# Hybrid encoder layer on eight cores: another order of set-up operators, other counts for the weight casts, and two pooling groups of blocks 0 and 1 on GpSimd

## The chip, the cores and the metric

The kernel runs on the 8 cores of one Trainium2 chip. Each core computes one sequence of the batch by itself; nothing is exchanged between cores. The time is in device microseconds (us) of the slowest core. Short names: PE is TensorE, DVE VectorE, ACT ScalarE, POOL GpSimd, SP the queue that issues most transfers.

## What is computed

One layer over x of shape (8, 4096, 1024), with D_FF 2816. Half of the mixed width (512) goes through a complex diagonal state-space recurrence of 32 groups, half through causal means over windows of 2, 4, 8 and 16 positions, 128 channels for each window:

```python
h = h + 0.5 * swiglu(rmsnorm(h, ffn1_norm), ffn1_w1, ffn1_w3, ffn1_w2)
z = rmsnorm(h, mix_norm) @ w_in
y_ssm = s5_mixer(z[..., :512], ...)        # B, diagonal recurrence over time, C, gelu, sigmoid gate
# pool_mixer, group gi with window w in (2, 4, 8, 16):
win_sum = csum[t] - csum[t - w]
outs.append(win_sum / minimum(t + 1, w) - v[:, :, gi])
y_pool = einsum(pooled, w_pool) * pool_scale
h = h + concat(rmsnorm(y_ssm, g1), rmsnorm(y_pool, g2)) @ w_out
h = h + 0.5 * swiglu(rmsnorm(h, ffn2_norm), ffn2_w1, ffn2_w3, ffn2_w2)
gate = sigmoid(rmsnorm(h, ple_gate_norm) @ w_ple_gate)
h = h + gate * rmsnorm(p @ w_ple_proj, ple_norm)
return rmsnorm(h, final_norm)
```

## The kernel before

A core walks over its sequence in 8 blocks of 512 positions. Channels stand on the 128 partitions and positions along the free axis. The spine of the program is a row of feed-forward passes, `ffn(w, f)` for block w and feed-forward f. They run in the order (0,1), (1,1), (2,1), (0,2), (3,1), (1,2), (4,1) and so on; below they are called pass 0, pass 1, pass 2, pass 3. Each pass has 22 up steps (two products of 8 matmuls, gate and value, of 512 columns) and 8 down steps (22 matmuls each). Every engine walks the same 30 steps. In an up step ACT makes the silu, DVE multiplies it with the second product into `hid`; TensorE may start up step m only when `hid` of step m-2 is written, since two pairs of banks alternate.

All other work is written by hand into those steps: each engine has a generator (`prologue`, `front_back`, `front`, `back`) that is advanced once ahead of every step by `next(side, None)`, and a `yield` ends what is done ahead of that step. So the place of the `yield`s sets on every engine in which step an operation stands, and an engine that waits in its side work does its share of the step only afterwards.

- Pass 0 carries `prologue()`: from the state-space parameters DVE builds powers of the transition (`pw`), the maps `Pr`, `Pi`, `Qr`, `Qni`, the table `Etab` (doubling, length L to 2L), and scales the maps; TensorE transposes the maps (tiles `PT`, read out by ACT into bf16 `PT`) and forms products of them (tiles `R`, masked by DVE into `RTt`). The counter `pro_dve` reaches 4 when `Pr` and `Pi` are there and 5 when they are scaled. These tiles use three psum banks in turn (`bank(key)`, freed by `m_free`).
- The weights lie in HBM as float32. Those of pass 0, and `win_ssm` and `win_pool`, come "direct": SP stages halves of a block into one of three stage buffers, and ACT casts each half into a weight slot (`cast(b, h)`, one half per step, two in a step from step 20 on) and writes the block to a bf16 scratch in HBM. All later passes load from scratch into four slots (`load`, the load of block n waits until block n-4 is used). The remaining weights are cast by transfers of the POOL queue, HBM to HBM (`casts_behind`): each waits for a count of feed-forward products, `f_full`. The count is 52 per pass: two per up step, one per down step, so 60 is in the fourth up step of pass 1.
- Pass 1 carries `front_back(0)`, pass 2 `front_back(1)`: the mixing of blocks 0 and 1, with the projection (tiles Z, P), the recurrence on DVE (`scan_in`, `scan`, `scan_out`, which sets `scan_done`), the state-space output (`ssm_out`, gelu), the pooling sums (`pool_sums`, ahead of up steps 13 to 16 on DVE, one group each), and the pooling product (`pool_out`, ahead of up step 17 on TensorE, which waits for `pool_ready`). POOL makes squares of the next x block in pass 1 (`x_squares(2)`), whose ring of loads SP refills (`ring`: the second round of four waits for the squares of the first).
- Pass 3 carries `front(0)` and so on: from there two passes repeat per block, and the change leaves their text as it is.

Of the kernel before, what the change touches and what calls it, by code (L numbers as in the profile page):

```python
# [47 lines left out]
def build_program(n_win=NWIN):  # L48
# [101 lines left out]
    number(*[("PT", g) for g in range(32)])  # L150
# [58 lines left out]
    with ExitStack() as st:  # L209
# [52 lines left out]
        t_mid, t_end = ([R[:, a:a + 528].rearrange("p (s c) -> p s c", s=8) for a in (0, 528)] for R in (R1, R2))  # L262
        vp4 = vpool[:].rearrange("p a (s c) -> p a s c", s=8)
# [77 lines left out]
        pool_ready = sem("pool_ready")  # L341
        g_sq = sem("g_sq")
# [62 lines left out]
        def tensor_program(pe):  # L405
# [206 lines left out]
            def chunk_state(w, q4):  # L612
                if q4 == 0:
                    if w == 0:
                        pe.wait_ge(rt_ready, 32)
                        for g in (29, 30, 31):
                            pe.wait_ge(*freed(("PT", g)))
# [40 lines left out]
            def prologue():  # L658

                for _ in range(10):  # L660
                    yield

                sum_x(1)
                yield
                yield

                pe.wait_ge(pro_dve, 4)
                for g in range(32):
                    gp = g % 16
                    hs = slice((g // 16) * 64, (g // 16) * 64 + 64)  # L670
                    key = ("PT", g)
                    begin(key)
                    pe.transpose(bank(key)[:, 0:64], Pr[hs, gp, :], ident[hs, hs])
                    pe.transpose(bank(key)[:, 64:128], Pi[hs, gp, :], ident[hs, hs]).then_inc(m_full, 1)
                    if g % 6 == 5 or g == 31:
                        yield
                yield
                yield

                pe.wait_ge(pro_dve, 5)  # L680
                for g4 in range(8):
# [9 lines left out]
                    if g4 in (0, 1, 3, 5):  # L691
# [241 lines left out]
        def scalar_program(act):  # L933
# [479 lines left out]
        def vector_program(dve):  # L1413
# [71 lines left out]
            def prologue():  # L1485
# [6 lines left out]
                yield  # L1492
# [6 lines left out]
                for k in range(2, 9):  # L1499
# [3 lines left out]
                    if k % 3 == 2:  # L1503
                        yield
# [7 lines left out]
                yield  # L1512
# [66 lines left out]
                for L in (1, 2, 4, 8, 16, 32):  # L1579
# [10 lines left out]
                    if L in (4, 16, 32):  # L1590
                        yield

                dve.wait_ge(*full(("PT", 31)))
                for g4 in range(4):
# [14 lines left out]
                    if g4 % 2 == 1:  # L1609
                        yield  # L1610

                for g4 in range(8):
# [10 lines left out]
                    if g4 in (0, 1, 3, 5, 7):  # L1623
                        if g4 > 1:
                            x_norm(1, (g4 - 3) // 2)
                        yield
                dve.wait_ge(rt_ready, 32)
                dve.memset(vp4[:, :, :, 0:2].rearrange("p a s c -> p (a s) c"), 0.0).then_inc(halo, 1)
                x_norm(1, 3)
                yield  # L1630

                for k in (4, 5, 6, 7):
                    yield
                    x_norm(1, k)
# [142 lines left out]
            def pool_sums(w, gi, tA, tB):  # L1777
# [44 lines left out]
            def front_back(w):  # L1822
# [33 lines left out]
                for qq in (1, 2, 3):  # L1856
# [274 lines left out]
        def pool_program(pool):  # L2131
# [32 lines left out]

            def casts_behind(*steps):
# [8 lines left out]
            casts_behind((44, "glu"), (50, "wout0"), (56, "wout1"), (62, "f2_up0"))  # L2174
# [252 lines left out]
```

## Time and profile before

| | us |
|---|---|
| median of 3 runs | 2603.41 (2600.12 to 2606.54) |
| profiled execution, its time | 2595.01 |
| its span on the slowest core, 6 | 2593.5 |
| spans of the eight cores | 2574.9 to 2593.5 |
| granted TensorE clock, mean of a core | 0.966 to 0.973 |
| PE busy | 2384.9 (92%) |
| DVE busy | 1287.0 (50%) |
| ACT busy | 994.8 (38%) |
| POOL busy | 241.7 (9%) |

All rows and times below are of core 6 in that one execution, counted from the start of its span. The passes 0 to 3 end at about 239, 444, 651 and 815 us; from there on a pair of passes takes about 289 us. "Idle before" a row is the time its engine stood still ahead of it, and the arrow names what ended it. A matmul of 512 columns at full granted clock comes every 0.216 us.

### The profile page before, as it was taken

How to read it: one execution, taken by the hardware profiler on the slowest of the kernel's cores; microseconds unless marked ns; L12 is line 12 of the kernel's file. 1: busy time of each engine (PE TensorE's matmuls, PEld its weight loads, DVE VectorE, ACT ScalarE, POOL GpSimd, SP SyncE). 2: the span in 40 equal slices, each digit the busy share in tenths (PEclk: the TensorE clock that was granted, in tenths of full speed). 3: DMA queues.
4: the chain of work that ended last, by engine and by line, in shares of the span. 5: the costliest groups of instructions: out<-in, count | busy, mean ns of one | idle time of the engine just before them, and what ended most of it. 6: DMA issues, size and time to landing. Idle time of an engine off the chain costs nothing.

```text
span 2593.5 us, 37489 instructions; the slowest of 8 cores (2574.9 to 2593.5 us)
## 1 busy us (share of the span) xinstructions
PE 2384.9 (92%) x12916; PEld 1090.1 (42%) x12916; DVE 1287.0 (50%) x2355; ACT 994.8 (38%) x1457; POOL 241.7 (9%) x206
## 2 busy tenths in 40 slices
PE   4677879779979999999999999999999999999997
PEld 1243434333434444444444444444444444444443
DVE  2663464452554535554374636554464635364334
ACT  4433333233333524254243524253243424253443
POOL 0000010000200301030000300030100200030130
PEclk8789989889989999999999999999999999999998
DMA  8969766797995476537654476536654566446452
GB/s 275 290 206 245 209 182 184 171 190 186 238 216 179 146 255 241 176 128 231 205 215 173 158 251 237 187 129 222 228 198 160 176 212 230 162 153 193 153 166 98
DMA packets 108071, 509.27 MB, mean 196 GB/s; under 512 B 12144, under 2 KB 12528, under 8 KB 72432
## 3 DMA queue, kind: packets, MB, share of 16 engines
q1 hardware_dynamic: 78336, 429.14, 50.0%
q0 software_dynamic: 8096, 24.77, 6.9%
q10 hardware_dynamic: 21456, 52.96, 6.1%
q8 instruction: 109, 1.79, 0.3%
q14 instruction: 74, 0.61, 0.1%
HBM read 473.41 MB, written 80.74 MB: 214 GB/s over the span
## 4 chain that ended last, share of the span: by engine, by line
PE 80%; DMA 12%; DVE 4%; issue 1%; ACT 1%; SPq 1%; DVEq 0%; POOL 0%; ACTq 0%; POOLq 0%
PE psum L452 41%; PE psum L465 21%; PE psum L427 8%; DMA sb_wslots<-wscratch 7%; PE psum L580 4%; DMA sb_hT<-wpack 4%; PE psum L596 2%; PE psum L416 1%; DMA sb_yT<-x 1%; DVE sb_R L1422 1%; DVE sb_R L1757 1%; ACT sb_wslots L1051 1%; DMA sb_pooled<-s5c 0%; DVE sb_sqF L1422 0%; DVE sb_hid L1422 0%
## 5 line engine op out<-in xcount | busy, mean ns | idle before, releaser
L452 PE MATMUL psum<-sb_hnF,sb_wslots 128*128 128x512 bf16 x5632 | 1289.0, 386 | 55.8 <-DMA sb_wslots<-wscratch 33.0
L452 PEld LDWEIGHTS psum<-sb_hnF,sb_wslots 128*128 128x128 bf16 x5632 | 552.5, 99 | 736.5 <-issue 104.7
L465 PE MATMUL psum<-sb_hid,sb_wslots 128*128 128x512 bf16 x2816 | 614.4, 380 | 3.4 <-DMA sb_wslots<-wscratch 3.3
L1422 DVE TENSOR_TENSOR sb_hid<-sb_silu_t,psum 128x512 bf16<-128x512 f32 x352 | 241.6, 686 | 695.7 <-PE psum L452 511.3
L465 PEld LDWEIGHTS psum<-sb_hid,sb_wslots 128*128 128x128 bf16 x2816 | 275.4, 98 | 337.1 <-issue 7.1
L957 ACT ACTIVATE sb_silu_t<-psum 128x512 f32<-128x512 f32 x352 | 210.1, 597 | 376.6 <-PE psum L452 367.7
L935 ACT ACTIVATE sb_sqF<-sb_hT 128x512 bf16<-128x512 f32 x200 | 122.7, 627 | 514.6 <-DVE sb_hT L1478 510.0
L1478 DVE SCALAR_TENSOR_TENSOR sb_hT<-psum,sb_hT 128x512 f32<-128x512 f32 x128 | 88.5, 691 | 428.4 <-PE psum L465 428.4
L427 PE MATMUL psum<-sb_hnM,sb_wslots 128*128 128x512 bf16 x744 | 170.0, 382 | 18.7 <-DMA sb_wslots<-wscratch 14.6
L2152 POOL TENSOR_TENSOR sb_R<-sb_R,sb_rstdE 128x512 f32<-128x512 f32 x56 | 82.0, 1465 | 1040.5 <-DVE sb_R L1667 1040.5
L1422 DVE TENSOR_TENSOR sb_sqF<-sb_sqF 128x512 bf16<-128x512 bf16 x234 | 111.6, 481 | 19.7 <-ACT sb_sqF L935 8.4
L427 PEld LDWEIGHTS psum<-sb_hnM,sb_wslots 128*128 128x128 bf16 x744 | 72.6, 98 | 108.1 <-issue 23.8
L580 PE MATMUL psum<-sb_yT,sb_wslots 128*128 128x512 bf16 x512 | 116.5, 379 | 0.0
L1431 DVE SCALAR_TENSOR_TENSOR sb_hnM<-sb_hT,sb_cols,sb_rstdM 128x512 bf16<-128x512 f32 x128 | 93.3, 778 | 2.1 <-ACT sb_rstdM L943 2.1
L2163 POOL TENSOR_TENSOR sb_sqF<-sb_yT 128x512 bf16<-128x512 f32 x40 | 43.9, 1121 | 532.0 <-PE psum L416 366.6
L1422 DVE TENSOR_TENSOR sb_R<-sb_R 128x1024 f32<-128x1024 f32 (+5 forms) x120 | 85.7, 753 | 5.2
L987 ACT ACTIVATE sb_R<-psum 128x512 f32<-128x512 f32 x64 | 38.0, 597 | 125.2 <-PE psum L427 83.0
L935 ACT ACTIVATE sb_hnM<-sb_hT 128x512 bf16<-128x512 f32 x64 | 40.3, 630 | 117.4 <-DVE sb_hT L1422 117.4
L944 ACT ACT_TABLE_LOAD x64 | 82.1, 1283 | 1.1
L939 ACT ACT_TABLE_LOAD x64 | 82.1, 1283 | 1.1
L416 PE MATMUL psum<-sb_sqF,sb_onesb 128*128 128x512 bf16 x118 | 39.1, 395 | 42.5 <-ACT sb_sqF L935 20.8
L1422 DVE TENSOR_TENSOR sb_R<-sb_Etab,sb_R 128x1024 f32<-128x1024 f32 x64 | 77.5, 1257 | 0.0
(137 smaller groups left out, 1673.3 us busy)
## 6 DMA issues: line engine op xcount, KB each, us to landing
sb_wslots<-wscratch SPq DMA_DIRECT2D x211, 1024.0 KB, 5.6
sb_wslots<-wscratch SPq DMA_DIRECT2D x120, 704.0 KB, 5.0
sb_yT<-x SPq DMA_DIRECT2D x96, 256.0 KB, 8.1
sb_hT<-wpack SPq DMA_DIRECT2D x17, 1024.0 KB, 14.4
out<-sb_hT ACTq DMA_DIRECT2D x64, 256.0 KB, 4.0
wscratch<-wpack POOLq DMA_DIRECT2D x15, 1024.0 KB, 21.9
sb_hT<-x ACTq DMA_DIRECT2D x56, 256.0 KB, 6.3
kept_h<-sb_hT SPq DMA_DIRECT2D x7, 2048.0 KB, 12.1
```

Of the source, the lines that this page charges most:

```text
L427: ins = pe.matmul(bank(key), lhsT=lhs(k), rhs=rhs[:, k, :], start=k == 0, stop=k == n - 1)
L452: ins = pe.matmul(up_bank(m, second), lhsT=slot_of(blk)[:, o:o + 128], rhs=hnF[:, k, :], start=k == 0, stop=k == 7)
L465: ins = pe.matmul(dn_bank(dt_), lhsT=slot_of(blk)[:, k * 128:(k + 1) * 128], rhs=hid[:, k, :], start=k == 0, stop=k == NM - 1)
L580: ins = pe.matmul(bank(key), lhsT=slot_of(blk)[:, o:o + 128], rhs=yT[:, k, :], start=k == 4, stop=k == 3)
L935: act.activation(out=dst, in_=src, func=AF.Square, bias=0.0, scale=1.0).then_inc(sem_, 1)
L939: nc.scalar.preload_act_table_set("natural_log_exp_and_others")
L944: nc.scalar.preload_act_table_set("silu_and_others")
L957: act.activation(out=silu_t[:, m % 2, :], in_=up_bank(m, 0), func=AF.Silu, bias=0.0, scale=1.0).then_inc(silu_done, 1)
L1422: return dve.tensor_tensor(out=o, in0=a, in1=b, op=op)
L1431: return dve.scalar_tensor_tensor(out=dst, in0=src, scalar=gain, in1=rstd[:], op0=ALU.mult, op1=ALU.mult)
L1478: dve.scalar_tensor_tensor(out=h, in0=dn_bank(dt_), scalar=0.5, in1=h, op0=ALU.mult, op1=ALU.add).then_inc(d_done, 1)
L2152: step(pool.tensor_tensor(out=t, in0=t, in1=rstdE[:], op=ALU.mult))
```

## The change

1. Pass 0: DVE makes all powers ahead of its first step and the maps four steps earlier; the four scalings of the maps stand one per step (steps 12 to 15) instead of two; the long tables (`e_table(16)`, `e_table(32)`) come behind them. TensorE transposes into 8 tiles of 512 columns instead of 32 tiles of 128, in steps 8 to 11 instead of 12 to 17, and the products `R` stand in steps 17 to 20 instead of 20 to 24. ACT reads the 8 tiles in steps 8 to 11, ahead of the weight cast of the step.
2. The POOL casts wait for other counts of `f_full`.
3. `wide_sums`: for blocks 0 and 1 the sums of the groups with windows 8 and 16 are made by POOL, in float32 scratch in `hnM`, and the POOL queue holds them between casts. The negative multiple of v, which DVE had in one instruction with the last addition, is one of its own there. TensorE waits for `pool_wide`, and DVE keeps the last positions for the next block (`keep_halo`) only after `pool_wide`.

```diff
 PE, prologue()
-                for _ in range(10):
-                    yield
-                sum_x(1)
-                yield
-                yield
+                for _ in range(8):
+                    yield
                 pe.wait_ge(pro_dve, 4)
...
-                    if g % 6 == 5 or g == 31:
+                    if g4 == 5:
+                        sum_x(1)
+                    if g4 % 2 == 1:
                         yield
-                yield
-                yield
+                for _ in range(5):
+                    yield
                 pe.wait_ge(pro_dve, 5)
...
-                    if g4 in (0, 1, 3, 5):
+                    if g4 in (1, 3, 5):
 DVE, front_back()
-                    pool_sums(w, qq, *t_end)
+                    if qq == 1:
+                        pool_sums(w, qq, *t_end)
                     yield
                 gelu_out(w, 3)
+                keep_halo(w)
 POOL
+            def wide_sums(w, gi):
+                tA, tB, tC = t_wide
+                wdw, v = POOLW[gi], vp4[:, gi, :, :]
+                def back_by(dst, src, n):
+                    pool.tensor_tensor(out=dst[:, n:8, :], in0=src[:, n:8, :], in1=src[:, 0:8 - n, :], op=ALU.add)
+                    step(pool.tensor_tensor(out=dst[:, 0:n, 1:66], in0=src[:, 0:n, 1:66], in1=src[:, 8 - n:8, 0:65], op=ALU.add))
+                if gi == 2:
+                    pool.wait_ge(hnM_ready, hm_nr[("mix", w)] + 8)
+                    for mt in range(4):
+                        pool.wait_ge(*freed(("P", w, mt)))
+                    pool.wait_ge(halo, w + 1)
+                back_by(tA, v, 1)
+                back_by(tB, tA, 2)
+                back_by(tA, tB, 4)
...
-            casts_behind((44, "glu"), (50, "wout0"), (56, "wout1"), (62, "f2_up0"))
+            casts_behind((60, "glu"), (64, "wout0"), (70, "wout1"))
+            casts_behind((73, "f2_up0"))
+            wide_sums(0, 2)
             x_squares(2)
-            casts_behind((78, "f2_up1"), (88, "f2_up2"), (98, "f2_up3"), *[(82 + 6 * j, "f2_up%d" % j) for j in range(4, 11)],
-                         (145, "proj"), (148, "f2_dn0"), (152, "f2_dn1"), (156, "f2_dn2"), (158, "f2_dn3"), (160, "f2_dn4"))
+            wide_sums(0, 3)
+            casts_behind(*[(74 + 5 * j, "f2_up%d" % j) for j in range(1, 6)], *[(64 + 7 * j, "f2_up%d" % j) for j in range(6, 9)])
+            wide_sums(1, 2)
+            wide_sums(1, 3)
+            casts_behind(*[(64 + 7 * j, "f2_up%d" % j) for j in range(9, 11)],
+                         (137, "proj"), (141, "f2_dn0"), (146, "f2_dn1"), (151, "f2_dn2"), (158, "f2_dn3"))
...
-                    casts_behind((174, "f2_dn5"), (176, "f2_dn6"), (178, "f2_dn7"), (182, "gate0"), (186, "gate1"))
+                    casts_behind((170, "f2_dn4"), (174, "f2_dn5"), (178, "f2_dn6"), (182, "f2_dn7"), (186, "gate0"), (190, "gate1"))
```

How it moves instructions, at three places. First ACT in the middle of pass 0, where a cast into `sb_wslots` is a half weight block, `sb_silu_t` the silu of an up step, and `sb_PT` a read-out of transposed maps. Before:

```order
L1051 CAST sb_wslots<-sb_hT 128x2048
L1054 DMA wscratch<-sb_wslots 128x4096
L957 ACTIVATE sb_silu_t<-psum 128x512
L1051 CAST sb_wslots<-sb_hT 128x2048
L948 CAST sb_PT<-psum 128x128 x6
L957 ACTIVATE sb_silu_t<-psum 128x512
L1051 CAST sb_wslots<-sb_e_bf 128x2048
L1054 DMA wscratch<-sb_wslots 128x4096
L948 CAST sb_PT<-psum 128x128 x6
```

After:

```order
L962 ACTIVATE sb_silu_t<-psum 128x512
L953 CAST sb_PT<-psum 128x512 x2
L1056 CAST sb_wslots<-sb_hT 128x2048
L940 ACTIVATE sb_sqF<-sb_yT 128x512 x2
L962 ACTIVATE sb_silu_t<-psum 128x512
L953 CAST sb_PT<-psum 128x512 x2
```

The read-outs stood behind the cast of their step, six small ones in each of six steps; now two large ones stand ahead of the cast in each of four steps.

Second, DVE at the scaling of the maps in pass 0, where `sb_hid` is an up step's product and the rows between are the scaling of a quarter of `Pr` and `Pi`. Before:

```order
L1422 TENSOR_TENSOR sb_hid<-sb_silu_t,psum 128x512
L1422 TENSOR_TENSOR sb_U<-sb_R,sb_vpool 128x512 x2
L1422 TENSOR_TENSOR sb_Sabf<-sb_R,sb_vpool 128x512 x2
L1422 TENSOR_TENSOR sb_R<-sb_U 128x512
L1422 TENSOR_TENSOR sb_R<-sb_Sabf 128x512
L1422 TENSOR_TENSOR sb_U<-sb_R,sb_vpool 128x512 x2
L1422 TENSOR_TENSOR sb_Sabf<-sb_R,sb_vpool 128x512 x2
L1422 TENSOR_TENSOR sb_R<-sb_U 128x512
L1422 TENSOR_TENSOR sb_R<-sb_Sabf 128x512
L1422 TENSOR_TENSOR sb_hid<-sb_silu_t,psum 128x512
```

After:

```order
L1427 TENSOR_TENSOR sb_hid<-sb_silu_t,psum 128x512
L1427 TENSOR_TENSOR sb_U<-sb_R,sb_vpool 128x512 x2
L1427 TENSOR_TENSOR sb_Sabf<-sb_R,sb_vpool 128x512 x2
L1427 TENSOR_TENSOR sb_R<-sb_U 128x512
L1427 TENSOR_TENSOR sb_R<-sb_Sabf 128x512
L1427 TENSOR_TENSOR sb_hid<-sb_silu_t,psum 128x512
```

Two quarters stood between two up products, and one stands there now.

Third, the POOL queue around the squares of x block 2 (`sb_sqF<-sb_e_bf`), where `wscratch<-wpack` is a weight cast. Before:

```order
L2144 DMA wscratch<-wpack 128x2x1024
L2144 DMA wscratch<-wpack 256x2048 x3
L2163 TENSOR_TENSOR sb_sqF<-sb_e_bf 128x512 x8
L2144 DMA wscratch<-wpack 256x2048 x10
```

After:

```order
L2158 DMA wscratch<-wpack 256x2048 x3
L2185 TENSOR_TENSOR sb_hnM<-sb_vpool 128x462
L2186 TENSOR_TENSOR sb_hnM<-sb_vpool 128x65
L2185 TENSOR_TENSOR sb_hnM<-sb_hnM 128x396
L2186 TENSOR_TENSOR sb_hnM<-sb_hnM 128x2x65
L2185 TENSOR_TENSOR sb_hnM<-sb_hnM 128x264
L2186 TENSOR_TENSOR sb_hnM<-sb_hnM 128x4x65
L2201 TENSOR_TENSOR sb_hnM<-sb_hnM,sb_pcorr 128x8x2
L2202 TENSOR_SCALAR sb_hnM<-sb_vpool 128x8x64
L2205 TENSOR_TENSOR sb_pooled<-sb_hnM 128x4x64 x2
L2177 TENSOR_TENSOR sb_sqF<-sb_e_bf 128x512 x8
```

The sums of the group with window 8 stand between the fourth cast and the squares; those of window 16 stand behind the squares, and both groups of block 1 stand behind eight more casts.

## Rows read from the trace of the kernel before

**Rows 1.** Busy time by stretch: passes 0 to 3, then the steady passes.
```profile
core 6: us, PE busy (x) PEld busy (x) DVE busy (x) ACT busy (x) POOL busy (x), PEclk, DMA share, GB/s
0.00:239.00 239.00, 162.94 (x739) 77.13 (x740) 123.63 (x279) 105.22 (x133) 2.92 (x7) 0.87 0.86 257
239.00:444.00 205.00, 164.68 (x980) 74.69 (x979) 98.47 (x187) 74.08 (x101) 16.11 (x13) 0.91 0.73 201
444.00:651.00 207.00, 166.78 (x976) 74.78 (x974) 90.35 (x177) 61.40 (x91) 6.61 (x11) 0.91 0.79 177
651.00:815.00 164.00, 142.08 (x748) 63.34 (x748) 82.65 (x145) 47.85 (x71) 13.95 (x16) 0.94 0.90 223
...
970.00:2593.00 1623.00, 1593.83 (x8627) 729.18 (x8625) 813.49 (x1435) 639.86 (x963) 179.33 (x142) 0.99 0.55 187
```

**Rows 2.** PE's waits in 0 to 800 us: us in total, times, longest.
```profile
PE psum L452 <- DMA sb_wslots<-wscratch: 33.0, 4, 18.3
...
PE psum L673 <- ACT sb_PT L948: 16.8, 5, 14.0
...
PE psum L688 <- DVE sb_R L1422: 13.8, 1, 13.8
```

**Rows 3.** Timeline of PE in pass 0: start us, us, [idle before <-releaser].
```profile
117.38 0.34 PE L673 MATMUL psum<-sb_ident,sb_R 64*128 64x64 f32 x1 [14.03 <-ACT sb_PT L948]
...
118.18 6.25 PE L452 MATMUL psum<-sb_hnF,sb_wslots 128*128 128x512 bf16 x16
...
125.92 3.63 PE L452 MATMUL psum<-sb_hnF,sb_wslots 128*128 128x512 bf16 x16
...
171.53 0.77 PE L688 MATMUL psum<-sb_R 64*128 64x128 f32 x2 [13.80 <-DVE sb_R L1422]
...
206.74 28.94 PE L465 MATMUL psum<-sb_hid,sb_wslots 128*128 128x512 bf16 x132
```

**Rows 4.** Timeline of ACT in pass 0: the cast of up step 12.
```profile
115.17 1.90 ACT L1051 CAST sb_wslots<-sb_hT 128x2048 bf16<-128x2048 f32 x1 [8.56 <-DMA sb_hT<-wpack]
```

**Rows 5.** Busy time by stretch, columns as in rows 1: pass 0 by parts.
```profile
29.00:110.00 81.00, 56.89 (x206) 21.78 (x206) 49.78 (x115) 43.36 (x42) 0.00 (x0) 0.82 0.97 304
110.00:230.00 120.00, 95.51 (x498) 51.93 (x499) 65.89 (x133) 46.34 (x68) 2.71 (x3) 0.87 0.81 238
```

**Rows 6.** DMA queues in 228 to 270 us: packets, MB, share of 16 engines.
```profile
q1 hardware_dynamic: 798, 5.64, 53.7%
q0 software_dynamic: 519, 2.06, 36.6%
```

**Rows 7.** Timeline of PE in passes 1 and 2.
```profile
265.82 5.80 PE L452 MATMUL psum<-sb_hnF,sb_wslots 128*128 128x512 bf16 x16 [18.26 <-DMA sb_wslots<-wscratch]
...
331.62 1.06 PE L484 MATMUL psum<-sb_RT,sb_U 128*64 128x128 bf16 x16 [8.17 <-DVE sb_Sabf L1775]
...
358.14 1.01 PE L513 MATMUL psum<-sb_pooled,sb_wpool 128*128 128x512 bf16 x2 [6.56 <-DVE sb_pooled L1806]
...
498.15 5.70 PE L427 MATMUL psum<-sb_hnM,sb_wslots 128*128 128x512 bf16 x16 [14.63 <-DMA sb_wslots<-wscratch]
...
530.20 1.06 PE L484 MATMUL psum<-sb_RT,sb_U 128*64 128x128 bf16 x16 [5.64 <-DVE sb_Sabf L1775]
...
553.17 1.01 PE L513 MATMUL psum<-sb_pooled,sb_wpool 128*128 128x512 bf16 x2 [5.31 <-DVE sb_pooled L1806]
```

**Rows 8.** Timeline of DVE: the same four additions beside POOL's squares and alone.
```profile
318.67 7.16 DVE L1422 TENSOR_TENSOR sb_R<-sb_Etab,sb_R 128x1024 f32<-128x1024 f32 x4
...
519.78 4.62 DVE L1422 TENSOR_TENSOR sb_R<-sb_Etab,sb_R 128x1024 f32<-128x1024 f32 x4
```

**Rows 9.** Timeline of POOL in that first stretch.
```profile
319.09 7.63 POOL L2163 TENSOR_TENSOR sb_sqF<-sb_e_bf 128x512 bf16<-128x512 f32 x4 [32.58 <-DMA sb_e_bf<-x]
```

**Rows 10.** Groups of POOL's instructions: busy us, mean ns.
```profile
L2153 POOL TENSOR_TENSOR sb_hT<-sb_hT,sb_R 128x512 f32<-128x512 f32 x56 | 73.8, 1319 | 8.3 <-POOL sb_R L2152 0.4
L2163 POOL TENSOR_TENSOR sb_sqF<-sb_yT 128x512 bf16<-128x512 f32 x40 | 43.9, 1121 | 532.0 <-PE psum L416 366.6 <-DMA sb_yT<-x 165.3
```

More of the change, by code:

```diff
@@ L149, in build_program @@
     number_x(1)
-    number(*[("PT", g) for g in range(32)])
+    number(*[("PT", g4) for g4 in range(8)])
     number(*[("R", g4) for g4 in range(8)])
@@ L510, in pool_out @@
                     pe.wait_ge(pool_ready, w + 1)
+                if gi == 2 and w < 2:
+                    pe.wait_ge(pool_wide, 2 * w + 2)
                 key = ("W", w, gi)
@@ L615, in chunk_state @@
                         pe.wait_ge(rt_ready, 32)
-                        for g in (29, 30, 31):
-                            pe.wait_ge(*freed(("PT", g)))
+                        for g4 in (5, 6, 7):
+                            pe.wait_ge(*freed(("PT", g4)))
                     for gb in range(2):
@@ L1064, in prologue @@
                 for s in range(27):
+                    if 8 <= s <= 11:
+                        for g4 in (2 * s - 16, 2 * s - 15):
+                            read_out(("PT", g4), PT[:, 4 * g4:4 * g4 + 4, :], bank(("PT", g4)).rearrange("p (g x) -> p g x", g=4))
                     if s < 20:
@@ L1577, in prologue, with e_table @@
                 yield
-                for L in (1, 2, 4, 8, 16, 32):
+                def e_table(L):
                     er0, ei0 = Etab[:, 0, 0:L, :], Etab[:, 1, 0:L, :]
@@ L1589, in prologue @@
                     step(tt(di, di, TE[:, 0:L, :], ALU.add))
-                    if L in (4, 16, 32):
-                        yield
-                dve.wait_ge(*full(("PT", 31)))
+                for L in (1, 2, 4, 8):
+                    e_table(L)
+                yield
+                dve.wait_ge(*full(("PT", 7)))
                 for g4 in range(4):
@@ L1807, in pool_sums @@
                                                    in1=cur[:, 4 * h:4 * h + 4, 2:66], op0=ALU.mult, op1=ALU.add)
-                if gi < 3:
+                if gi == 1 and w < 2:
+                    ins.then_inc(pool_ready, 1)
+                    dve.wait_ge(pool_ready, w + 1)
+                elif gi < 3:
                     step(ins)
@@ L2163, in x_squares @@
                     pool.tensor_tensor(out=sqF[:, k, :], in0=src[:, k % 4, :], in1=src[:, k % 4, :], op=ALU.mult).then_inc(x_sq, 1)
+            def wide_sums(w, gi):
[12 more added lines that the diff above has]
+                back_by(tA, tB, 4)
+                cur = tA
+                if wdw >= 16:
+                    step(pool.tensor_tensor(out=tB[:, :, 1:66], in0=tA[:, :, 1:66], in1=tA[:, :, 0:65], op=ALU.add))
+                    cur = tB
+                if w == 0:
+                    step(pool.tensor_tensor(out=cur[:, :, 2:4], in0=cur[:, :, 2:4], in1=pcorr[:, gi, :].rearrange("p (s c) -> p s c", s=8), op=ALU.mult))
+                step(pool.tensor_scalar(out=tC[:, :, 2:66], in0=v[:, :, 2:66], scalar1=-float(wdw), scalar2=None, op0=ALU.mult))
+                by_place = pooled[:, gi, :].rearrange("p (j h c) -> p h j c", j=4, h=2)
+                for h in range(2):
+                    ins = pool.tensor_tensor(out=by_place[:, h, :, :], in0=tC[:, 4 * h:4 * h + 4, 2:66], in1=cur[:, 4 * h:4 * h + 4, 2:66], op=ALU.add)
+                ins.then_inc(pool_wide, 1)
+                pool.wait_ge(pool_wide, 2 * w + gi - 1)
             def casts_behind(*steps):
```

42 lines of the change are left out of this document (22 added, 20 removed).

## The prediction

> **What bounds the kernel now.** I read the busy time by stretch first, since the change touches only passes 0 to 3. From 970 us to the end PE is busy 98% of the time (1593.8 of 1623) at a granted clock of 0.99, and nothing there is changed [rows 1]. Before 815 us it is otherwise: PE is idle for 239.0 - 162.9 = 76 us in pass 0, 40 in pass 1, 40 in pass 2 and 22 in pass 3, together 178 us, of which about 29 lie ahead of the first product [rows 1]. So at most some 150 us are to be had, all of them in the first 815.
>
> PE's waits name them [rows 2]: weight loads from scratch (33.0 us), read-outs of the transposed maps by ACT (16.8), the scaled maps of DVE (13.8, one wait). The timelines add the scan (8.17 and 5.64), the pooling sums (6.56 and 5.31), and a load of `win_pool` (14.63) [rows 7]. A long wait costs more than itself: behind the wait of 14.03 us sixteen matmuls took 6.25 us, later 3.63 [rows 3], 2.6 us more at the lower of the two clock levels, 1.2 against 2.4 GHz.
>
> Behind all of it stand the DMA engines. In 29 to 110 us they are busy 97% of the time at 304 GB/s, then 81% to 230 [rows 5]; pass 3 has 90%, pass 2 79%, pass 1 73% [rows 1]. What TensorE gains must fit under that.
>
> **The change part by part.** The profiled execution took 2595.0 us (span 2593.5 and 1.5 around it); the median of the runs is 2603.4, 8.4 above. I sum against the profiled time and add the same difference.
>
> *A, the order in pass 0.* Two waits and their echo stand to go. The wait of 14.03 us [rows 3] arises since only three psum banks take the transposes, and ACT, which must empty them, is itself held by a cast that waits 8.56 us for its staged weights and starts at 115.17 [rows 4]. The transposes now stand four steps earlier, and ACT reads them ahead of the cast. Up steps 12 and 13 then run during the wait; step 14 needs the silu behind that same cast, and starts near 115.2 + 1.9 + 0.6 + 0.7 = 118.4, where step 12 starts today [rows 3]. The wait of 13.80 us is DVE scaling two quarters of the maps in a step, two steps running, while TensorE asks for the result one step earlier than its own up product would. One quarter is 4.2 us (the twelve instructions' start to start; eight of 0.69 us carry it), so a step becomes about 4.9 us against PE's 3.45, and TensorE asks two steps later. The rest of the map waits, 16.8 - 14.0 = 2.8, goes too [rows 2]. All together 14.0 + 13.8 + 2.8 = 30.6, with two restarts at the lower clock about 35.
>
> What is late next is the DMA. A half block is 1.05 MB read and 0.52 written, 5.2 us at 304 GB/s, and a half of a down block 1.08 MB, 3.6 us. Behind the cast at 115.2 come 5 and 16 of them: 26 + 58 = 84 us, so the last lands near 199, and the last down product ends near 206 against 235.7 today [rows 3], 29 us earlier. From the other side, the DMA engines stand idle for 0.19 x 120 = 23 us in that stretch [rows 5], and the `glu` cast that leaves it frees some 4: 27 us. I take -27. The far ends: -35, all waits gone, and -12, if staging in three buffers leaves half of the idle DMA time as it is. Hidden cost: DVE's 46 small operations ahead of its first step (about 12.8 us, where it waits 11 for the silu anyway) and ACT's two read-outs of 0.6 us in four steps; the staged loads, which ACT waits for there, cover them. Without that cover they are 1 to 5 us, inside the ends.
>
> *B, two casts leave the change of passes.* In 228 to 270 us the POOL queue moved 2.06 MB and took 36.6% of the DMA time, 15.4 us, while all SP loads took 53.7% for 5.64 MB [rows 6]. In it lies the wait of 18.26 us for the second weight block of pass 1, with 2.2 us of slow matmuls behind (5.80 less 3.63) [rows 7]. `wout0` and `wout1` are what the queue carried. Taken out, the load comes about 15 us earlier. I take -15; the ends are -20 (all) and -5 (pass 0 now ends earlier, and its own backlog takes the place).
>
> *C, pass 1 becomes denser.* It carries 9 casts instead of 6. At 15.4 us for 2.06 MB a 1 MB cast is about 7.5 us of DMA time; three are 22 us on top of 0.73 x 205 = 150, in a pass that is to take some 185: 93%. A new wait for a load is likely. I take +4, ends 0 and +14 (a wait like that of 14.63).
>
> *D, the two wide sums on POOL.* The price is bounded by POOL's own rows: 2.0 to 2.2 ns an element for squares alone (1121 ns for 512), 2.6 for float32 additions (1319) [rows 10], 3.7 beside DVE (7.63 us for four) [rows 9]. Group 8 is about 2600 elements in ten instructions, group 16 about 3150: 5.5 to 9.8 and 6.5 to 11.7 us. In pass 1 that ends some 9 us before `pool_out` asks, with the squares between; in pass 2 the margin is 20. So the waits of 6.56 and 5.31 go, with 2 us of slow matmuls and two waits of 0.6: -15. Against it, POOL slows DVE on the scan. The same four additions took 4.62 us alone and 7.16 beside four squares [rows 8]: 0.64 us per square of 1.04 to 1.12. At that share of its length, group 8 adds 4 to 5 us to the scan of block 0, and both groups, with 2 us of slack, 5 to block 1, where POOL does nothing today. Both waits for the scan, 8.17 and 5.64, grow by that [rows 7]. Net -15 + 9 = -6. The ends: -14 (DVE unhurt) and +10 (each element at 3.7 ns, all of it on the scan).
>
> The Trainium skill bears on this (SBUF — State Buffer, section "SBUF: two separate sides"): the port pair that DVE and GpSimd share is locked for a whole instruction, and a DVE operation with two SBUF inputs fully blocks behind a GpSimd operation. The rows agree that DVE is held, but for 0.64 us of each operation, not its whole. By the rule D would be about +1 instead of -6, inside the ends.
>
> *E, pass 2.* Casts at counts 106, 112, 118 become 106, 113, 120, so the 14.63 us wait keeps its neighbours; then three bunch behind the sums where three were spread. One cast less in all. -2, ends -12 and +8. *F, pass 3.* Of three casts at its start one stays, one is added later, 90% becomes less [rows 1]: -4, ends -12 and +4.
>
> Sum: -27 - 15 + 4 - 6 - 2 - 4 = -50. Profiled 2545, median 2553.
>
> **The rivals.** *The DMA takes it back.* Pass 0 yields 12, B 10, C costs 10, the rest as above less 4: -20, 2583. For it: 97% where the stages run full [rows 5]. Against: that stretch also shows that three buffers suffice to fill the engines. *The loads improve everywhere.* With the wait of 14.63 and its slow matmuls gone too (-15) and pass 3 at -12: -75, 2528. Against: the transfers around it hardly move. *Slower.* If POOL's strided views cost about 2.3 times its contended rate, 8.5 ns an element, the two groups take 49 us. Then `pool_out` waits some 20 us in each block, the scans another 5, the second ring of x is asked for 15 us late, and the casts queued behind come in bunches (+15): +60 against -44 of A, B, C, E and F, +16, 2619. It turns to loss at about 7.5 ns an element. No row of POOL is above 3.7. *It does not do what it says*: the order rows show the moves, so only that all waits are renamed; within 8 us of no change.
>
> **How the numbers follow.** Forecast (-36 to -64): 0.53. DMA takes it back (-8 to -36): 0.22. Loads improve everywhere: 0.15. Nothing moves: 0.05. Slower: 0.05. The range holds 8 in 10 from -80 to -15: 2523 to 2588. About 0.3%, 8 us, is what a measurement can tell from no change: faster 0.90, same 0.05, slower 0.05.
>
> **What would show it.** In the new profile: no wait of over 3 us for `sb_PT`, none for the scaled maps; pass 0 ends near 211; DMA share above 0.93 from 110 us on; the wait near the third up step of pass 1 under 5 us; waits for the scan of 10 to 14 us; none for `pooled`; DVE's scans longer beside POOL than in the passes without it; the wait for `win_pool` in pass 2 still there. A pass 0 that ends after 225, or a wait for POOL at `pool_out`, would make it wrong.

## The result, and the profile after

The changed kernel takes 2573.4 us (median, 2569.98 the fastest) against 2603.4 before: the ratio is 0.989, with a 95% interval of 0.986 to 0.992, so it is faster by 21 to 36 us. The profiled execution took 2573.4 us against 2595.0. The forecast was 2553, 50 us faster. The time lies inside the range, but its gain is below that of the likeliest case (36 to 64 us) and inside the rival "the DMA takes it back" (8 to 36 us). In some executions the four cores of one die run at a lower granted clock than the others and take longer; such cores are left out of every time below.

First the busy time by stretch of the changed kernel, core 6, cut at the ends of its passes; columns as in [rows 1].

```profile
0.00:216.00 216.00, 157.79 (x738) 73.92 (x738) 123.90 (x279) 102.55 (x108) 0.91 (x5) 0.92 0.93 290
216.00:429.00 213.00, 167.63 (x979) 75.48 (x979) 91.41 (x168) 73.53 (x101) 35.82 (x38) 0.90 0.84 197
429.00:624.00 195.00, 163.62 (x975) 74.25 (x974) 90.72 (x161) 61.53 (x91) 24.28 (x28) 0.93 0.77 182
624.00:803.00 179.00, 156.46 (x874) 69.83 (x875) 86.64 (x155) 55.87 (x83) 13.73 (x16) 0.91 0.83 207
943.00:2571.00 1628.00, 1599.50 (x8651) 731.62 (x8648) 813.03 (x1438) 641.52 (x965) 179.03 (x142) 0.99 0.57 188
```

Pass 0 is 23 us shorter and its DMA share rose from 0.86 to 0.93; from 110 us on it is 0.92, where the forecast wanted above 0.93. But pass 1 is 213 us long instead of 205. PE's waits in 0 to 800 us of the changed kernel say why (us in total, times, longest), beside [rows 2]:

```profile
PE psum L454 <- DVE sb_hid L1427: 28.3, 9, 7.6
PE psum L429 <- DMA sb_wslots<-wscratch: 24.5, 2, 13.4
PE psum L467 <- DMA sb_wslots<-wscratch: 21.6, 1, 21.6
...
PE psum L486 <- DVE sb_Sabf L1779: 16.5, 2, 8.7
...
PE psum L467 <- ACT sb_wslots L1056: 6.4, 3, 5.5
```

The waits for `sb_PT`, for the scaled maps and for `pooled` are gone. The third row is new: one wait of 21.6 us. The timeline of PE in the changed kernel shows where it stands.

```profile
205.40 7.79 PE L467 MATMUL psum<-sb_hid,sb_wslots 128*128 128x512 bf16 x22 [5.53 <-ACT sb_wslots L1056]
...
289.15 1.06 PE L486 MATMUL psum<-sb_RT,sb_U 128*64 128x128 bf16 x16 [8.67 <-DVE sb_Sabf L1779]
...
371.17 6.83 PE L467 MATMUL psum<-sb_hid,sb_wslots 128*128 128x512 bf16 x22 [21.62 <-DMA sb_wslots<-wscratch]
...
482.40 6.24 PE L429 MATMUL psum<-sb_hnM,sb_wslots 128*128 128x512 bf16 x16 [13.40 <-DMA sb_wslots<-wscratch]
...
521.61 1.07 PE L486 MATMUL psum<-sb_RT,sb_U 128*64 128x128 bf16 x16 [7.81 <-DVE sb_Sabf L1779]
```

It is the second down step of pass 1, and it takes the place of the wait of 18.26 us near the third up step [rows 7]. POOL's timeline in the 65 us ahead of it:

```profile
301.43 4.51 POOL L2177 TENSOR_TENSOR sb_sqF<-sb_e_bf 128x512 bf16<-128x512 f32 x4 [5.38 <-DMA sb_e_bf<-x]
305.90 1.00 POOL L2185 TENSOR_TENSOR sb_hnM<-sb_vpool 128x462 f32<-128x462 f32 x1
...
313.95 1.42 POOL L2205 TENSOR_TENSOR sb_pooled<-sb_hnM 128x256 bf16<-128x256 f32 x2
315.95 1.19 POOL L2158 DMA_DIRECT2D wscratch<-wpack  x2 [0.58 <-POOL sb_pooled L2205]
328.19 0.55 POOL L2158 DMA_DIRECT2D wscratch<-wpack  x1 [11.06 <-PE psum L454]
338.42 0.55 POOL L2158 DMA_DIRECT2D wscratch<-wpack  x1 [9.68 <-PE psum L454]
384.14 0.55 POOL L2158 DMA_DIRECT2D wscratch<-wpack  x1 [45.17 <-PE psum L467]
```

The DMA-issuing rows are the casts. The two at 315.95 are `f2_up1` and `f2_up2`. Their counts (79 and 84) were reached at about 294 and 304 us, by the matmuls counted in PE's timeline, but the casts stood behind the squares until 305.9 and behind the second wide sum until 315.4, and left together; two more follow within 23 us. The DMA view of 316 to 371 us (queue, packets, MB, share of the 16 engines; then each kind of issue with KB and median us to landing) shows what the loads met:

```profile
q0 software_dynamic: 1038, 4.04, 53.3%
q1 hardware_dynamic: 930, 2.85, 25.3%
...
wscratch<-wpack POOLq DMA_DIRECT2D x4, 1024.0 KB, 34.1
sb_wslots<-wscratch SPq DMA_DIRECT2D x4, 704.0 KB, 32.2
```

Four casts take 53% of the engines' time. That is 0.533 x 55 / 4.04 = 7.3 us per MB, against 4.9 us for queue q1, which has SP's loads. A weight block lands 32 us after its issue, when a down step lasts 4.9 us.

### The profile page after: what moved, and what is told of

The parts are those of the page before. It is cut to its first block, busy times and chain, and to the rows that moved or that the text cites. A ratio compares the mean times of both kernels' runs of the same rounds, so it can differ in the third digit from the quotient of the medians.

```text
span 2571.8 us, 37441 instructions; the slowest of 8 cores (2552.2 to 2571.8 us)
## 1 busy us (share of the span) xinstructions
PE 2384.6 (93%) x12916; PEld 1088.6 (42%) x12916; DVE 1277.8 (50%) x2319; ACT 992.0 (39%) x1433; POOL 276.2 (11%) x246
## 4 chain that ended last, share of the span: by engine, by line
PE 82%; DMA 11%; DVE 3%; ACT 2%; issue 1%; SPq 0%; POOL 0%; ACTq 0%; DVEq 0%; POOLq 0%
PE psum L454 41%; PE psum L467 22%; PE psum L429 8%; DMA sb_wslots<-wscratch 5%; PE psum L584 4%; DMA sb_hT<-wpack 4%; PE psum L600 2%; DMA sb_e_bf<-x 1%; PE psum L418 1%; DMA sb_e_bf<-wpack 1%; DVE sb_R L1761 1%; ACT sb_wslots L1056 1%; DMA sb_yT<-x 1%; DVE sb_R L1427 0%; DVE sb_sqF L1427 0%
## 5 line engine op out<-in xcount | busy, mean ns | idle before, releaser
L467 PE MATMUL psum<-sb_hid,sb_wslots 128*128 128x512 bf16 x2816 | 619.2, 382 | 28.0 <-DMA sb_wslots<-wscratch 21.6
L584 PEld LDWEIGHTS psum<-sb_yT,sb_wslots 128*128 128x128 bf16 x512 | 50.1, 98 | 61.2 <-issue 2.6
```

Of the source, the lines that this page charges most:

```text
L467: ins = pe.matmul(dn_bank(dt_), lhsT=slot_of(blk)[:, k * 128:(k + 1) * 128], rhs=hid[:, k, :], start=k == 0, stop=k == NM - 1)
L584: ins = pe.matmul(bank(key), lhsT=slot_of(blk)[:, o:o + 128], rhs=yT[:, k, :], start=k == 4, stop=k == 3)
```

## The experiments

All kernels and the two of the case are compared by one measure: the medians over the cores of the lengths of passes 0 to 3, and the sum of PE's waits for loads from scratch in passes 1 and 2, worked out from the timelines of PE. In the last four rows the medians are of cores 4 to 7 alone, and there is no total time. The ratio is that of the times to the kernel before on the same chip, with its 95% interval. How far a pass can be trusted shows in e9 and e10, whose programs are the same up to the casts of pass 3: on the same four cores their pass 1 differs by 3.9 us.

| kernel | pass 0 | pass 1 (DMA waits) | pass 2 (DMA waits) | pass 3 | ratio |
|---|---|---|---|---|---|
| before | 206.5 | 202.6 (14.2) | 205.0 (24.1) | 165.4 | 1 |
| changed | 186.5 | 212.6 (22.7) | 192.7 (16.1) | 163.4 | 0.989 (0.986 to 0.992) |
| e1 order only | 198.7 | 199.6 (8.6) | 204.7 (24.6) | 164.6 | 0.9936 (0.9905 to 0.9968) |
| e2 casts only | 206.5 | 206.6 (12.8) | 193.0 (14.9) | 163.9 | 0.9954 (0.9926 to 0.9982) |
| e3 sums only | 206.9 | 206.0 (18.4) | 209.8 (27.3) | 166.6 | 1.0010 (0.9988 to 1.0032) |
| e4 changed, without sums on POOL | 184.9 | 206.9 (10.9) | 191.1 (14.2) | 162.6 | 0.9866 (0.9830 to 0.9902) |
| e5 one cast ahead | 187.8 | 208.8 (16.8) | 194.1 (16.0) | 166.3 | 0.9863 (0.9841 to 0.9885) |
| e6 spread | 187.1 | 198.4 (3.9) | 202.3 (21.4) | 164.4 | 0.9857 (0.9838 to 0.9876) |
| e7 one group | 188.3 | 211.1 (17.4) | 192.1 (15.3) | 165.2 | 0.9897 (0.9861 to 0.9933) |
| e8 order and four casts | 186.9 | 188.9 (0.0) | 209.3 (26.1) | 168.0 | 0.9862 (0.9842 to 0.9883) |
| e9 spread in pass 1 alone | 188.0 | 193.9 (3.5) | 192.1 (13.0) | 165.4 | |
| e10 and late gates | 189.0 | 197.8 (2.8) | 191.4 (13.8) | 157.5 | |
| e11 two casts held | 186.8 | 217.2 (24.5) | 193.5 (15.0) | 165.9 | |
| e12 changed, again | 185.8 | 216.4 (24.0) | 194.0 (16.0) | 164.1 | |

### The parts of the change alone: e1 to e4

e1 takes the new order of pass 0 alone (part 1 of the change).

> The kernel before with the new order of the set-up operators in pass 0 alone; cast counts and pooling sums as before. Theory (the terms add): the waits for the transposed and the scaled maps are gone, pass 0 ends about 21 us earlier (near 217), and the whole time falls by 18 to 24 us, ratio about 0.992. Rival (the staged loads and the casts of glu, wout0 and wout1, still at counts 44 to 56, meet in the shorter end of pass 0 and the start of pass 1): pass 0 gains 21, but the wait of 18.26 us near the third up step of pass 1 grows to over 25, and the whole gains less than 12 us.

Neither quite: the total fell by 0.32 to 0.95%, but pass 0 gained only 7.8 us, not 21. The wait at the start of pass 1 fell as well, not rose. What pass 0 lost again shows on core 3 of e1: the down steps wait for ACT's casts of staged weights (first two rows; the third is the wait near the third up step of pass 1).

```profile
185.53 6.45 PE L465 MATMUL psum<-sb_hid,sb_wslots 128*128 128x512 bf16 x22 [3.90 <-ACT sb_wslots L1052]
213.53 7.80 PE L465 MATMUL psum<-sb_hid,sb_wslots 128*128 128x512 bf16 x22 [10.27 <-ACT sb_wslots L1052]
258.20 6.35 PE L452 MATMUL psum<-sb_hnF,sb_wslots 128*128 128x512 bf16 x16 [7.46 <-DMA sb_wslots<-wscratch]
```

These waits for ACT are 13.8 us in e1 and 5.5 in e4, by the medians of the cores. The two differ in the counts of the POOL casts, those at counts 44 to 56 first: in 150 to 230 us of e1, on core 6, POOL's queue has 15.5% of the DMA time, 12.4 us, beside the staged loads:

```profile
q1 hardware_dynamic: 2678, 12.48, 61.7%
...
q0 software_dynamic: 544, 1.57, 15.5%
```

e2 takes the new counts of the casts alone (part 2).

> The kernel before with the new counts of the POOL casts alone; order and pooling sums as before. Both theories: the wait of 18.26 us near the third up step of pass 1 goes to under 4. Theory (the new wait of 21.6 us in the down steps of pass 1 comes from the counts themselves, nine casts in one pass, five of them at counts 79 to 99): a wait of 12 us or more for wslots in pass 1 after 330 us, and the whole within 8 us of before. Rival (it comes from the casts that stood behind the wide sums in POOL's queue and went out together): no such wait over 6 us, and the whole 12 to 20 us faster.

The wait at the third up step of pass 1 went in both theories and in the run. The DMA wait of pass 1 was 12.8 us and its largest piece 9.65 us, in the down steps: between the two theories. The new counts without the sums make about half of the new wait, and there too `f2_up1` and `f2_up2` leave together, behind the squares. Not foreseen by either: pass 2 became 12.0 us shorter, and the whole is 12 us faster (5 to 19).

e3 takes the sums on POOL alone (part 3), at the old counts.

> The kernel before with the sums of groups 8 and 16 of blocks 0 and 1 on POOL alone; order and cast counts as before. Theory: the waits for pooled (6.56 and 5.31 us) are gone, the scan waits grow by 0.5 to 3 us each: 5 to 12 us faster, ratio 0.996 to 0.998. Rival (DVE pays on the scan what it saves, since two engines share SBUF access): scans of blocks 0 and 1 later by 5 us each and the whole within 3 us of before.

The theory falls: passes 1 and 2 are 3.4 and 4.8 us longer, and the total lies between 3 us faster and 8 us slower than before. The waits for `pooled` (6.6 and 5.3) are gone, but the scan waits grew from 8.2 to 10.8 and from 5.6 to 9.4, and the DMA waits by 4.2 and 3.2. On core 6:

```profile
328.87 1.06 PE L486 MATMUL psum<-sb_RT,sb_U 128*64 128x128 bf16 x16 [11.65 <-DVE sb_Sabf L1779]
491.99 5.23 PE L429 MATMUL psum<-sb_hnM,sb_wslots 128*128 128x512 bf16 x16 [15.71 <-DMA sb_wslots<-wscratch]
529.84 1.06 PE L486 MATMUL psum<-sb_RT,sb_U 128*64 128x128 bf16 x16 [9.70 <-DVE sb_Sabf L1779]
```

e4 is the changed kernel with the sums back on DVE:

```diff
-            wide_sums(0, 2)
             x_squares(2)
-            wide_sums(0, 3)
...
-            wide_sums(1, 2)
-            wide_sums(1, 3)
```

> The changed kernel without the pooling sums on POOL (DVE makes them as before); new order and new counts stay. Theory (the counts make the new wait of 21.62 us): it stays at 12 us or more, waits for pooled of 5 to 7 us come back in both blocks, and the kernel is 5 to 12 us slower than the changed one (2578 to 2586). Rival (POOL's queue, held by the wide sums until 315 us, let two casts go together): f2_up1 and f2_up2 go out at their counts, 5 counts apart, the wait falls under 8 us, and the kernel is as fast as the changed one or faster (2560 to 2573).

Each theory has one half. Waits for `pooled` came back (4.4 and 5.3), yet passes 1 and 2 are 5.7 and 1.6 us shorter than in the changed kernel, and the wait fell to 10.9 us, not under 8. By the total times the two kernels are not told apart. The casts `f2_up1` and `f2_up2` still leave together, behind the squares, but at 304 us, with a longer way to the next two (core 6):

```profile
304.25 1.13 POOL L2144 DMA_DIRECT2D wscratch<-wpack  x2
331.17 0.55 POOL L2144 DMA_DIRECT2D wscratch<-wpack  x1 [25.79 <-PE psum L452]
341.40 0.55 POOL L2144 DMA_DIRECT2D wscratch<-wpack  x1 [9.68 <-PE psum L452]
```

### What makes the wait of pass 1: e5, e7, e11

e5 lets one cast go ahead of the second wide sum:

```diff
+            casts_behind((79, "f2_up1"))
             wide_sums(0, 3)
-            casts_behind(*[(74 + 5 * j, "f2_up%d" % j) for j in range(1, 6)], ...
+            casts_behind(*[(74 + 5 * j, "f2_up%d" % j) for j in range(2, 6)], ...
```

> The changed kernel, with one cast (f2_up1) ahead of the sums of the widest group of block 0 in POOL's queue, so that it goes out near 305 us and f2_up2 alone near 316, 10 to 12 us apart instead of together. Theory (the wait of 21.6 us comes from two casts that POOL's queue held back and let go together at 316 us, right ahead of two more): the DMA wait of pass 1, 22.7 us as the median of the cores, falls to 10 to 14 us, as without the sums (10.9), and pass 1 from 212.6 to 203 to 208 us; the whole 5 to 9 us faster than the changed kernel. Rival (it is the amount in that stretch that counts, not the two together): DMA wait above 18 us, whole within 4 us of the changed kernel.

The DMA waits fell to 16.8 us and pass 1 to 208.8: the direction of the first theory, at half its size. e7 leaves only the group of window 16 on POOL (`wide_sums(w, 3)`), for block 0 ahead of the squares, so that nothing stands between the squares and the casts.

> The changed kernel with only the widest group (window 16) on POOL; DVE makes the group with window 8 again. It asks what POOL's sums cost DVE. Theory (POOL beside DVE lengthens the scan by its own busy time): half the POOL work, so the scan waits of passes 1 and 2, 8.7 and 9.2 us, fall to 7 and 7, no wait for pooled above 2 us, and POOL's queue is free some 9 us earlier, so the DMA wait of pass 1 falls towards 11: 4 to 9 us faster than the changed kernel, level with the version without sums on POOL. Rival (any POOL work beside the scan costs the same): scan waits stay at 8.5 to 9.

Half right. In pass 2 the scan wait fell from 9.2 to 5.8, nearly all that the sums had cost there (5.6 without them); in pass 1 it stayed at 8.5. The DMA waits of pass 1 fell to 17.4 us, not towards 11, and the whole was not measurably faster than the changed kernel. e11 has no sums on POOL at all and only holds the two casts back:

```diff
-            casts_behind(*[(74 + 5 * j, "f2_up%d" % j) for j in range(1, 6)], ...
+            casts_behind((87, "f2_up1"), (87, "f2_up2"), *[(74 + 5 * j, "f2_up%d" % j) for j in range(3, 6)], ...
```

> New order, new counts, DVE makes all pooling sums, POOL does none; but f2_up1 and f2_up2 wait for count 87 instead of 79 and 84, so that they go out together at 316 to 320 us, where the sums on POOL let them go in the changed kernel. Theory (most of what the sums on POOL cost in pass 1 is this delay, not DVE being slowed): the DMA wait of pass 1 rises from 10.9 us to 18 to 24, pass 1 from 206.9 to 212 to 216. Rival (the sums slow the loads or DVE themselves): DMA wait stays below 14 and pass 1 at 205 to 209.

The wait came, just above the 18 to 24 us of the theory. POOL's casts and PE's wait in e11, core 6:

```profile
321.41 1.13 POOL L2144 DMA_DIRECT2D wscratch<-wpack  x2 [17.46 <-PE psum L452]
325.80 0.55 POOL L2144 DMA_DIRECT2D wscratch<-wpack  x1 [3.26 <-PE psum L452]
336.03 0.55 POOL L2144 DMA_DIRECT2D wscratch<-wpack  x1 [9.68 <-PE psum L452]
...
369.36 7.70 PE L465 MATMUL psum<-sb_hid,sb_wslots 128*128 128x512 bf16 x22 [22.20 <-DMA sb_wslots<-wscratch]
```

24.5 us of DMA waits, against 24.0 in e12, the changed kernel on the same chip. So casts held up give a wait of that size, and the work of the sums is not needed for it. The hold-up is not quite that of the changed kernel: `f2_up3`, at count 89, follows 4 us behind the two, against 9 to 11. That it would be exactly the whole wait is therefore not shown.

What the waits follow is not that two casts leave together, as they do in e2 and e4 too, but within what time four of them leave. From `f2_up1` to `f2_up4` it is 70 us in e9, 36 in e4, 32 in e5, 31 in e7, 20 in the changed kernel, 22 in e12 and 15 in e11, by the medians, and the DMA waits of pass 1 are 3.5, 10.9, 16.8, 17.4, 22.7, 24.0 and 24.5 us. In the last three the first cast also leaves 6 to 20 us later than in the others, nearer to the down steps; no run separates the two.

> The changed kernel as it is, on the same chip as the three runs ahead of it, as their yardstick. All theories: ratio to the kernel before 0.986 to 0.992, pass 1 near 212.6 us with 22.7 us of DMA waits, pass 2 near 192.7 with 16.1.

Pass 2 was as expected there; pass 1 was 3.8 us longer (216.4) than in the first profile, with the wait 1.3 us longer. That is the size of what can differ between chips or executions.

### Where the casts should lie: e6, e8, e9, e10

e8 moves only the first four casts, e6 spreads those of both passes, e9 takes e6's counts in pass 1 and the changed kernel's in pass 2, e10 also puts the gates later. All four have the new order and the sums on DVE. The counts of `f2_up1` onwards:

```diff
 e8:  78, 88, 98, 106, 112, 118, 124, ...          (the old ones)
 e6:  79, 88, 96, 101, 103, 105, 111, 123, 129, 134
 e9:  79, 88, 96, 101, 103, 106, 113, 120, 127, 134
-e9:  (186, "gate0"), (190, "gate1")
+e10: (198, "gate0"), (204, "gate1")
```

> The new order with only the first four casts (glu, wout0, wout1, f2_up0) at their new counts, all later ones at the old counts; DVE makes all pooling sums. Theory (the two terms of pass 0 and of the change of passes hang on these casts alone): pass 0 185 us and no load wait near the third up step of pass 1, so pass 1 as short as 190 to 196 us (seven casts instead of nine), but pass 2 back at 205 with 24 us of DMA waits: the whole near 2566 to 2574. Rival (the wait in the down steps of pass 1 comes with the four casts themselves): pass 1 at 204 or more.

Its theory held: no DMA wait in pass 1, 188.9 us (even below the 190 expected), and pass 2 at 209.3. The four casts themselves do no harm.

> The new order, DVE makes all pooling sums, and the casts behind f2_up1 stand at counts that put fewer of them between 300 and 360 us and two where the DMA engines were 36 to 57% busy (end of pass 1, start of pass 2): 79, 88, 96, 101, 103, 105, 111, then 123 instead of 120, behind the load of win_pool. Theory (where a cast lies counts more than how many there are): against the version without sums on POOL (pass 1 206.9 us with 10.9 of DMA waits, pass 2 191.1 with 14.2), the DMA waits fall to under 5 us in pass 1 and under 8 in pass 2, passes near 200 and 185, the whole 2550 to 2558. Rival (the DMA engines are full either way and the waits move to another load): within 4 us of that version, 2562 to 2570.

Pass 1 as expected, pass 2 not: 202.3 us. The total could not be told from e4, as its rival said, though not because the waits of pass 1 had to come back somewhere (e9 below). With `f2_up8` behind the load of `win_pool` four casts leave within 36 us (the first at 492.85 on core 3), and a wait follows at an up step that had none in e4. POOL and PE of that core in e6:

```profile
503.21 0.55 POOL L2144 DMA_DIRECT2D wscratch<-wpack  x1 [9.81 <-PE psum L452]
520.36 0.55 POOL L2144 DMA_DIRECT2D wscratch<-wpack  x1 [16.60 <-PE psum L452]
528.39 0.72 POOL L2144 DMA_DIRECT2D wscratch<-wpack  x1 [7.48 <-PE psum L452]
```

```profile
554.56 5.24 PE L452 MATMUL psum<-sb_hnF,sb_wslots 128*128 128x512 bf16 x16 [12.05 <-DMA sb_wslots<-wscratch]
```

> New order, DVE makes all pooling sums; pass 1's casts at the thin counts of the run before (79, 88, 96, 101, 103) and pass 2's at the changed kernel's (106, 113, 120, 127, 134). It asks whether two distributions that were each good in one pass can be had together. Theory (each wait belongs to the casts that lie right ahead of it): pass 1 near 198 us as in the spread version, pass 2 near 191 as in the version without sums on POOL, the two together 389 against 398 to 401 in the three versions measured, and the whole 7 to 10 us faster than the version without sums, ratio to the kernel before near 0.983. Rival (the DMA engines have a fixed amount to move in the two passes, and what pass 1 does not wait pass 2 does): the two together 396 to 401, ratio 0.986.

Pass 1 took 193.9 and pass 2 192.1, together 386.0; e12 takes 410.4 on the same four cores, e8, e4 and e6 398 to 401 by their eight. The theory held in the sum (386 against 389 expected), and the amount to be moved is not what fixes the two passes. On core 6 no wait is left in the down steps of pass 1 above 2.2 us, while `win_pool` still waits in pass 2:

```profile
PE psum L427 <- DMA sb_wslots<-wscratch: 13.0, 1, 13.0
...
PE psum L465 <- DMA sb_wslots<-wscratch: 6.8, 4, 2.2
```

There was room: in e4, core 3, the DMA engines are busy only 36 to 57% of the time (the last column but one) where no or few casts are due, at the change from pass 1 to pass 2 and at the end of pass 2.

```profile
400.00:416.00 16.00, 11.06 (x43) 4.35 (x41) 5.78 (x11) 7.34 (x9) 0.00 (x0) 0.89 0.36 133
416.00:440.00 24.00, 23.60 (x101) 10.29 (x102) 9.38 (x15) 7.36 (x12) 0.55 (x1) 0.93 0.57 150
580.00:605.00 25.00, 21.87 (x101) 9.56 (x99) 7.88 (x15) 8.20 (x11) 0.00 (x0) 1.00 0.51 162
```

> The kernel of the run ahead of this one, with the last two casts of pass 3 (gate0, gate1) at counts 198 and 204 instead of 186 and 190, behind the projection of the embedding. Theory: the DMA waits of pass 3 (10.8 to 13 us in all versions) fall to 7 or less and pass 3 from 163 to 158 to 160 us, and the load of gate0 in pass 4 is not late. Rival: pass 3 does not change by more than 2 us, as its waits come from the casts ahead of those two.

Pass 3 fell to 157.5 us with 7.8 us of DMA waits, against 165.4 with 16.9 in e9 and 164.1 with 12.7 in e12; no load is late in pass 4, whose length stays at 150.9. At the end of pass 3 e10 stands at 763.2 us and e12 at 788.7, by the medians of the four cores: 25 us ahead of the changed kernel. There is no total time for it, so whether it is the fastest as a whole stays open; that these passes are shorter is measured.

## Why the prediction was right in part, step by step

By the medians of the eight cores the end of pass 3 moved from 809.0 to 783.5 us, 25.5 earlier; the steps together said 50.

- **What bounds the kernel**: right. From pass 4 on nothing changed (150.9 us for pass 4 in every kernel), and all gains and losses lie ahead of it.
- **A, -27, and B, -15**: 42 expected. e8, which has the order and the four casts and no more, has pass 0 shorter by 19.6 and pass 1 by 13.7: 33. So three quarters of the sum, and the two waits and the 18.26 us went as said. Where it was split wrongly: the order alone gives only 7.8 in pass 0 and the casts alone nothing there; 11.8 us need both, since the casts at counts 44 to 56 run beside the staged loads that bound pass 0 once its other waits are gone. I had counted only 4 us for one of them. On core 6 the last down product of pass 0 ends at 213 us instead of 206: up steps that come earlier wait more for `hid` (22.7 us instead of 17.1, by the medians), and the last down steps wait for staged weights (6.2). The same e8 has its passes 2 and 3 longer than the kernel before by 4.3 and 2.6 us, which no term had.
- **C, +4, and E, -2**: both sizes missed, in opposite directions. From e8 to e4 pass 1 becomes 18.0 us longer and pass 2 18.2 shorter. I had priced three more casts in pass 1, but one of the six that I counted there before, `wout0`, leaves 12 us ahead of the pass (226.44 us on core 6), and a price by DMA time says little: with the seven casts of e8 in pass 1 the DMA waits there are 0.0 us. The casts that moved into pass 1 were ones that waits of pass 2 hung on: "the transfers around it hardly move" looked at one load, while pass 2 of e4, with nine casts, the first five 7 counts apart, instead of ten, the first seven 6 apart, has 14 instead of 26 us of waits. Which of the two does it, the number or the spacing, no run tells apart. Together they are 0, where I had +2. That the sum did not suffer is luck: two misses of 14 and 16 us cancelled; the expected new wait came, but as one of 8 to 10 us in e2 and e4.
- **D, -6**: this is the step that failed. It is +9 (e4 against the changed kernel at the end of pass 3, 774.5 and 783.5) and +11 in e3 (809.0 and 819.7), 15 us beside the forecast and the largest part of what is missing. These are medians over cores that spread by 17 to 29 us in one execution, so the size is rough; by its total time e3 lies between -3 and +8, which still excludes -6. Its two named parts came near: -12 for `pooled`, and the scan waits longer by 2.6 and 3.8 us in e3, where I had 4 to 5 and 5. (The waits for the scan are 8.7 and 9.2 us in the changed kernel, under the 10 to 14 forecast: in pass 1 the scan of e4, without the sums, is waited for only 5.7 instead of 8.2 us.) Missing was what stands behind the sums in POOL's queue. I had put the bunch of casts into the rival "slower" alone, as something that needs POOL at 8.5 ns an element. It needs only that squares and sums stand in the queue while two counts pass, and that the casts then leave some 10 us nearer to the next two: 11.8 us more of DMA waits (10.9 to 22.7), a wait that e11 gives without any sum.
- **F, -4**: -5.4 from e8 to e4, and -2.0 from the kernel before to the changed one: right as far as a pass can be told.
- **The rivals**: "The DMA takes it back" came nearest with -20, but its reason, no room in the engines, is not what the runs show. e9 and e10 carry the same casts and wait 3.5 and 2.8 us in pass 1; the bound is where the casts lie. The total of the sum, -50, would have been about -35 with D as measured.

The port rule of the Trainium skill (SBUF — State Buffer, section "SBUF: two separate sides"), by which DVE is held for whole instructions of POOL, gave +1 for D. DVE's groups in 470 to 524 us of the changed kernel, and in 462 to 510 us of e4, where POOL does nothing:

```profile
L1761 DVE TENSOR_TENSOR_SCAN sb_R<-sb_rho,sb_Wc,sb_R 128x64 f32<-128x64 f32 x32 | 12.1, 454 | 0.0
L1427 DVE TENSOR_TENSOR sb_R<-sb_Etab,sb_R 128x1024 f32<-128x1024 f32 x8 | 11.3, 1467 | 0.0
```

```profile
L1757 DVE TENSOR_TENSOR_SCAN sb_R<-sb_rho,sb_Wc,sb_R 128x64 f32<-128x64 f32 x32 | 8.0, 328 | 0.0
L1423 DVE TENSOR_TENSOR sb_R<-sb_Etab,sb_R 128x1024 f32<-128x1024 f32 x6 | 7.0, 1219 | 0.0
```

A scan instruction became 126 ns longer, an addition of a table 248: 32 x 0.126 + 8 x 0.248 = 6.0 us for 18.7 us of busy POOL. The means hide that half of these scans ran before POOL began. The sixteen beside POOL took twice as long as the same sixteen in e4 (changed kernel first):

```profile
499.71 8.03 DVE L1761 TENSOR_TENSOR_SCAN sb_R<-sb_rho,sb_Wc,sb_R 128x64 f32<-128x64 f32 x16
```

```profile
485.88 4.01 DVE L1757 TENSOR_TENSOR_SCAN sb_R<-sb_rho,sb_Wc,sb_R 128x64 f32<-128x64 f32 x16
```

POOL was busy for 7.40 of these 8.03 us. By the rule the two would add up to 4.01 + 7.40 = 11.4 us. So the trace agrees that DVE pays, but not that every instruction holds the other out.

## What to carry to other kernels

When compute work moves to an engine that also issues transfers, price what is queued behind it: a transfer whose condition is fulfilled leaves late, and late means nearer to the next. Spread background transfers over time and not over a counter, since a count here lasts 1.8 to 3 us in up steps and 4.9 in down steps; then look for the stretches in which the DMA engines are least busy and put them there. Two changes that relieve the same resource are not to be summed from their separate waits, as e1, e2 and e4 show (7.8 and 0 alone, 21.6 together in pass 0).

## What the runs showed of the hardware

A cast from float32 to bf16 in HBM, through POOL's queue, cost 7.3 us of all DMA engines per MB of the 4.04 MB counted in 316 to 371 us of the changed kernel, one and a half times what the transfers of queue q1 cost there (4.9). The Trainium skill (DMA: Bandwidth & Descriptors, section "SWDGE vs HWDGE vs iDMA") says that a transfer that changes the type can be issued from GpSimd alone. The trace agrees as far as it goes: in that stretch the four casts are the 4.04 MB of the software queue q0. By that rule they can't be taken out from behind the sums by another queue, only by their place in POOL's own.

POOL suffers beside DVE as well. The first addition of a wide sum, 462 elements of float32, took 1.00 us at 305.90 us, 2.2 ns an element, but 2.77 us in the first sum, where it began beside sixteen of DVE's scans (270.83 to 274.85 us); those took 4.02 us, no longer than alone:

```profile
272.94 2.77 POOL L2185 TENSOR_TENSOR sb_hnM<-sb_vpool 128x462 f32<-128x462 f32 x1
```

The rest of that sum ran beside DVE's table additions, and it lasted 14 us in all (272.9 to 287.1), above the 5.5 to 9.8 that I had bounded by POOL's other rows, and that of window 16 lasted 9.5, inside its bounds.
